# The w2 transfers of each expert issued from ScalarE's DMA queue

### What is the reference?

```
def block_ffn(args):
    rows, e = args
    xb = hf[rows]
    return (jax.nn.silu(xb @ w1[e]) * (xb @ w3[e])) @ w2[e]

y_rows = lax.map(block_ffn, (row_tok.reshape(n_blk, MOE_ROW_BLOCK), blk_expert))
y_rows = y_rows.reshape(p_rows, d) * row_w[:, None]
return jax.ops.segment_sum(y_rows, row_tok, num_segments=n)
```

### What does the change do?

The loop over the two halves of w2 is taken out of SyncE's `expert` and put into a new function `second_half` in ScalarE's program. It is called before `expert_act` in the loop over the experts, in the loop over overflow items, and for the last item. The wait, slot, source and semaphore of each transfer stay the same.

```diff
@@ SyncE, expert
                         load(n, turns, slot_512(n), w13_v[m][:, e, 8 * hf:8 * hf + 8, :].rearrange("p o k n -> p (o k) n"))
-                for hf in range(2):
-                    n = n0 + 4 + hf
-                    load(n, turns, slot_w2(n), w2_v[:, e, 2 * hf:2 * hf + 2, :].rearrange("p o k n -> p (o k) n"))
@@ ScalarE
+            def second_half(n0, turns, e):
+
+                for hf in range(2):
+                    n = n0 + 4 + hf
+                    act.wait_ge(chunk_used, turns * RING + (n - RING + 1))
+                    act.dma_start(slot_w2(n), w2_v[:, e, 2 * hf:2 * hf + 2, :].rearrange("p o k n -> p (o k) n")
+                                  ).then_inc(arrived[n % RING], 16)
+
             def expert_act(n):
...
             with act.Fori(0, E - 1) as n:
+                second_half(D_0, n, bass.ds(n, 1))
                 expert_act(n)
             act.wait_ge(tables_ready, 1)
             items = act.value_load(n_over[0:1, 0:1], min_val=0, max_val=OVER)
             with act.Fori(0, OVER) as t:
                 with act.If(t < items):
+                    e = act.value_load(item_e[0:1, bass.ds(t, 1)], min_val=0, max_val=E - 1)
+                    second_half(D_0, t + (E - 1), bass.ds(e, 1))
                     expert_act(t + (E - 1))
                 act.end_ifs()
+            second_half(D_0, items + (E - 1), slice(E - 1, E))
             expert_act(items + (E - 1))
```

### Where does the old version spend its time?

One profiled execution on the slowest core, in us unless ns is written; L12 is line 12 of the kernel. 1 busy time (PEld: TensorE's weight loads), 2 busy tenths in 40 slices (PEclk: granted clock), 3 DMA queues, 4 the chain that ended last, 5 costly groups with the idle time before them and its releaser, 6 DMA issues.

```text
span 1759.5 us, 23092 instructions
## 1 busy us (share of the span) xinstructions
PE 1589.8 (90%) x9334; PEld 920.7 (52%) x9334; DVE 586.0 (33%) x949; ACT 331.2 (19%) x473; POOL 21.3 (1%) x35
## 2 busy tenths in 40 slices
PE   4688999998999998899899998998989989899887
PEld 3368888998998778533333333333333333333333
DVE  1024444443444455333223232232332322323224
ACT  2033344344334442200100001001000010000101
POOL 2000000000000002000000000000000000000000
PEclk9589999999999996999899898999998989989999
DMA  9999889899899540499999999999999999999992
GB/s 331 344 349 329 273 286 267 290 324 312 287 325 338 190 180 1 194 368 399 395 389 399 393 408 378 408 393 391 395 387 403 395 396 387 399 393 409 377 401 84
DMA packets 208485, 588.10 MB, mean 334 GB/s; under 512 B 18602, under 2 KB 174378, under 8 KB 183210
## 3 DMA queue, kind: packets, MB, share of 16 engines
q1 hardware_dynamic: 206960, 586.04, 88.3%
q10 hardware_dynamic: 1476, 1.33, 0.2%
HBM read 585.12 MB, written 2.23 MB: 334 GB/s over the span
## 4 chain that ended last, share of the span: by engine, by line
PE 80%; DVE 7%; issue 4%; DMA 4%; SPq 2%; ACT 2%; ACTq 0%; DVEq 0%
PE bank L743 25%; PE bank L527 22%; PE bank L790 16%; PE bank L805 4%; PE bank L776 4%; DMA ring<-in_w_ada 4%; PE bank L513 3%; DVE xs L1440 3%; SPq L362 2%; DVE buf_a L1432 1%; PE bank L494 1%; ACT buf_a L1038 1%; PE bank L758 1%; PE bank L702 1%; DVE w_lo L1098 1%
## 5 line engine op out<-in xcount | busy, mean ns | idle before, releaser
L743 PE MATMUL bank<-ring,c_route 128*64 128x512 f32 x2048 | 452.6, 594 | 5.1 <-issue 2.5
L743 PEld LDWEIGHTS bank<-ring,c_route 128*64 128x64 f32 x2048 | 152.8, 137 | 294.5 <-issue 292.8
L790 PE MATMUL bank<-ring,buf_a 128*64 128x512 f32 x1024 | 290.5, 731 | 15.8 <-issue 15.8
L1098 DVE TENSOR_TENSOR w_lo<-ring,w_hi 128x1024 fp32r<-128x1024 f32 x144 | 176.3, 1225 | 245.5 <-ACT w_hi L864 245.4
L1440 DVE TENSOR_TENSOR xs<-xs,bank 128x512 f32<-128x512 f32 x256 | 158.7, 682 | 211.8 <-PE bank L805 210.7
L864 ACT CAST w_hi<-ring 128x1024 fp32r<-128x1024 f32 x144 | 150.9, 1048 | 251.9 <-PE bank L527 249.5
L790 PEld LDWEIGHTS bank<-ring,buf_a 128*64 128x64 f32 x1024 | 96.4, 167 | 186.6 <-issue 186.5
L1038 ACT ACTIVATE buf_a<-bank 64x512 f32<-64x512 f32 x32 | 18.9, 590 | 832.3 <-PE bank L743 832.2
L527 PE MATMUL bank<-h_hi,w_hi 128*128 128x256 f32 x512 | 148.1, 289 | 9.1 <-issue 4.7
L805 PE MATMUL bank<-buf_b,buf_a 64*128 64x512 f32 x512 | 135.3, 627 | 18.5 <-DVE xs L1440 16.4
L527 PE MATMUL bank<-h_lo,w_hi 128*128 128x256 f32 x512 | 146.1, 285 | 0.0
(11 more groups left out here) (241 smaller groups left out, 1286.8 us busy)
## 6 DMA issues: line engine op xcount, KB each, us to landing
ring<-in_w SPq DMA_DIRECT2D x192, 2048.0 KB, 9.9
ring<-in_w_ada SPq DMA_DIRECT2D x48, 2048.0 KB, 14.3
ring<-in_w_in SPq DMA_DIRECT2D x28, 2048.0 KB, 11.2
ring<-in_w_out SPq DMA_DIRECT2D x8, 2048.0 KB, 11.0
buf_a<-in_x SPq DMA_DIRECT2D x1, 2048.0 KB, 7.8
xs<-in_x SPq DMA_DIRECT2D x1, 2048.0 KB, 11.5
out<-buf_g SPq DMA_DIRECT2D x4, 512.0 KB, 2.7
buf_mr<-in_norm_final_w ACTq DMA_DIRECT2D x1, 1024.0 KB, 11.5
```

The source lines that it names most:

```text
L743: last = mm(h_ps[CAP * m:CAP * (m + 1), :], xe[:, 8 * hf + k, :], w[m][:, k, :], start=hf == 0 and k == 0, stop=hf == 1 and k == 7)
L790: last = mm(y_ps[q][CAP * half:CAP * (half + 1), :], ggT[:, 2 * hf + k, :], w[:, k, col:col + 512], start=hf == 0 and k == 0, stop=hf == 1 ...
L1098: v.tensor_tensor(w_lo[:, qr % 2, :], quarter(n, qr), w_hi[:, qr % 2, :], ALU.subtract).then_inc(w_lo_ready, 1)
```

### How fast was the old version?

| what | value |
| --- | --- |
| median of the runs | 1763.85 us |
| lowest and highest | 1761.21, 1765.97 us |
| profiled execution's span | 1759.5 us |
| PE busy | 1589.8 us (90%) |
| DVE busy | 586.0 us (33%) |
| ACT busy | 331.2 us (19%) |
| DMA queue q1 (SyncE's), moved | 586.04 MB, 88.3% of 16 engines |
| DMA queue q10 (ScalarE's), moved | 1.33 MB, 0.2% |
| GB/s in the slices of the expert loop | 368 to 409 |
| chain that ended last | PE 80%, DVE 7%, issue 4%, DMA 4% |
| ring<-in_w transfers (w1, w3, w2) | 192 of 2048 KB, 9.9 us median from issue to landing |

### What happened to the run time?

Run time stayed within half a per cent, up by 0.41%.

| | before | after |
| --- | --- | --- |
| median of five runs | 1763.01 us | 1770.07 us |
| lowest and highest | 1760.9, 1765.97 us | 1765.18, 1772.06 us |
| profiled execution's span | 1759.5 us | 1763.4 us |
| ratio after / before | | 1.0041, 95% interval 1.0024 to 1.0058 |

The kernel became 7.1 us slower, by the interval 4.2 to 10.2 us. Its profiled execution is the fastest of its five (1765.18 us), so the two traces differ by less than the medians, and they are compared here stretch by stretch.

A forecast was written before the change was run, and what follows sets the result against it. TensorE was taken to set the pace in the expert loop. The first expert's late w2, 10.5 us, plus 1 to 2 us of lower clock gave 1763.85 + 12 = 1775.8 us; predicted 1775.5 us, range 1770 to 1784.

The forecast's parts named there:

- The loop should hardly move: Expert loop: w2 waits for its ring slot under either engine, and two issues under half a microsecond each fit ScalarE's idle time.
- The rival, 1 us lost per expert by interleaving: Expert loop: interleaved w2 and w13 land late in every expert, 1 us each, 1807 us; no separate chance given.
- The first w2 lands late, 10.5 us: First expert: w2 issued behind the final norm's load, second half lands near 760 us, next expert starts 10.5 us later.
- The sum: From 736 us: w13 4 MB, norm 1 MB and w2 4 MB, 9.4 million bytes at 400 GB/s, take 23.6 us.
- the rival for a 3 us loss: First expert: ScalarE's queue gets most DMA engines, both halves land by 750 us, 1767 us; chance within 0.3% was 0.07.
- VectorE's tables: Before the second expert: the chain until 753.7 us, expected to fall off the path and give back nothing more.
- TensorE's idle time costs 1 to 2 us more: First expert's start: idling while waiting for w2 puts TensorE at its lower clock, another 1 to 2 us.
- Nothing ahead of the experts moves: Stages before the final norm's load: the prediction named no change there and counted no time for them.
- The forecast of 12 us: Whole kernel: total loss added to 1763.85 us, giving 1775.8 us; chance of slower 0.89.
- TensorE has no slack to regain the loss: After the first expert: TensorE cannot make up the lost time later, so all 12 us stay in the total.

### Why the prediction held in its sign and overstated the size

The slowdown has one cause, shown by runs: the first expert's w2 transfers are issued too late, which costs about 10 us. About 3 us of that come back in an earlier stage, and 7.1 us were measured. With those two alone moved to ScalarE, at the place where the change has them, and all other w2 left on SyncE, the kernel took 1772.25 us (ratio 1.0054). With all w2 on ScalarE but the first expert's two transfers issued about 75 us sooner it took 1759.66 us (ratio 0.9983). In the changed kernel's trace TensorE waits once for w2, 11.2 us, and the stretch from the gather of the tokens to the second expert's first matmul grows from 49.57 to 60.03 us.

- **The loop should hardly move: right.** Waits, traffic and clock of the loop are the same (393 and 395 GB/s, clock 0.93 in one stretch of 160 us), and PE has no wait for a transfer there. From the second expert's first matmul to the end, four traces with the loop's w2 on SyncE have 1004.87, 1004.9, 1005.34 and 1007.17 us, four with it on ScalarE 1004.47, 1004.62, 1005.23 and 1006.98. In the loop either engine stands waiting for TensorE to release the slot when it issues w2 (SyncE before, six times in the 100 us from 1000 us on; ScalarE after, 29 times from 760 to 1740 us), and the end of the loop did not move with the choice. The rival, 1 us lost per expert by interleaving, did not occur.
- **The first w2 lands late, 10.5 us: right, in size and nearly in make.** The sum had w13, the norm's weight and w2 share the DMA engines at 400 GB/s, and the second w2 half landing 22 us after the final norm's load was issued; it landed 22.5 us after (751.8 - 729.33), with 9.44 MB moved at 387 GB/s. Its matmuls did not wait, since those of the first half, begun at 747.2 us, were running. The second expert started 10.46 us later relative to the gather. The engines were shared as assumed: issuing w2 ahead of the norm's 1 MB took 3.3 us off this stretch. That ScalarE's queue would get most of the engines, the rival for a 3 us loss, did not occur: in the 19.7 us while the next expert's w13 was moving it had 42.5% of them, SyncE's 52.5%. VectorE's tables fell off the path as forecast: TensorE's 1.3 us wait for them before the second expert is gone.
- **TensorE's idle time costs 1 to 2 us more: wrong, it cost none.** The first expert's 32 matmuls with w2 took 9.2 us after the wait and 9.4 us before the change, where they began at the lower clock without that wait. Granted clocks, the eighth number, of the kernel before and then of the kernel after:

```profile
744.00:748.50 4.50, 4.50 (x12) 1.56 (x14) 4.05 (x15) 1.14 (x1) 0.00 (x0) 0.50 1.03 441
748.50:753.50 5.00, 4.83 (x22) 1.40 (x18) 3.58 (x15) 0.00 (x0) 0.00 (x0) 0.99 0.78 279
```

```profile
747.00:752.00 5.00, 4.80 (x14) 1.61 (x16) 0.00 (x0) 0.00 (x0) 0.00 (x0) 0.55 0.80 341
752.00:756.40 4.40, 4.40 (x24) 1.64 (x22) 0.00 (x0) 0.00 (x0) 0.00 (x0) 1.00 0.58 179
```

  The first 4.5 to 5 us are at or near 0.50, which is 1.2 GHz of 2.4, and the rest at the full clock, with the long wait as without it.
- **Nothing ahead of the experts moves: the larger of the two steps that failed.** The forecast of 12 us counted only from the final norm's load on, and put the stages ahead of it at nothing. In all three traces with the loop's w2 on ScalarE and nothing else added, ScalarE's first DMA, a small store at 136 us, took 4.1 to 4.2 us, against 6.0 to 6.4 in the three with it on SyncE. TensorE waits behind it for ScalarE's next cast, and its next 48 matmuls then took 6.0 us against 7.4 to 8.5. Chain of waits of the kernel before and then of the kernel after:

```profile
136.25 5.96 ACTq L886
...
144.68 7.40 PE bank L527 x48
```

```profile
136.44 4.14 ACTq L883
...
143.07 6.01 PE bank L524 x48
```

  Over these 48 the granted clock was 1.00 in the three traces with the short store and 0.79, 0.77 and 0.67 in the three with the long one. The two differences sum to about 3.2 us in the pair of before and after (1.8 and 1.4). The kernel with all w2 on ScalarE and the first two issued early has the same short store and no wait for w2, which fits its being 2.8 us faster than the kernel before (ratio 0.9983, interval 0.9975 to 0.9992). The kernel with only the first two moved, and late, has the long store and lost 9.8 us. With a small load issued first on ScalarE's queue, which brought the store to 1.15 us in both kernels, the change cost 9.1 us, uncertain by an estimated 2.8 us. So the 7.1 us are about 10 us lost and about 3 us gained in a stage that the diff does not touch. That split is read from the traces: the times agree with it but do not by themselves tell 9.1 from 7.1 us. Why the store is shorter when the loop issues from ScalarE was not settled.
- **TensorE has no slack to regain the loss: right.** Behind the second expert's start nothing got shorter beyond the scatter of the traces, as the eight lengths above show.

The final time of 1770.07 us lies at the low edge of the range, 1770 to 1784. It would lie at about 1773 us without the gain ahead of the experts, an estimate from the 3.2 us of the traces.

### What carries over to other kernels?

A queue that issues in order is also a plan of how far ahead each transfer may run. Before moving a prefetch to another engine, look for the first one, not the typical one, and for what stands ahead of it in the new engine's program: here 31 of 32 pairs moved free of charge and one cost 10 us, which an issue 75 us sooner gives back. And where an engine's first DMA takes microseconds on the path, an early small load is worth a try: one of 8 KB made the kernel before 3.9 us faster.

### What did the runs show of the hardware?

The first DMA that ScalarE issued took 4.1 to 6.4 us of its time and the next one of the same form 0.53 us. After one small load at 0.79 us, itself 0.4 us long, it took 1.15 us.

The clock granted to one stretch differs between executions of one kernel with the same work ahead: the last 32 small matmuls of the logits took 6.69 us in one trace of the kernel before, at a granted clock of 0.50, and 3.51 us in the other, at 1.00. The Trainium skill, TensorE: Matmul & The Clock Gate, section "Part 1: The HAM clock gate (the "warmup" mystery)", says that the number of matmuls that run at the lower clock varies from run to run of one kernel, and these rows agree. From the first matmuls of the logits to the gather the two traces of this one kernel differ by 6.6 us (46.6 and 40.0), nearly what a change of 0.4% is worth. Between the kernels before and after, the offset of 8.7 us at the gather would have hidden most of a loss of 10.5.
